# Second-half down-projection of three layers: six of eight output blocks as three seven-product pairs

### What does this kernel compute?

```python
D_FF = ((8 * D_MODEL // 3 + 255) // 256) * 256      # 2816

def swiglu_ffn(x, w_in, w_out):
    g, u = jnp.split(x @ w_in, 2, axis=-1)
    return (jax.nn.silu(g) * u) @ w_out
...
        xp = xp + swiglu_ffn(rmsnorm(xp, ffn_norms[i]), *ffn_params[i])
        xs = xs + swiglu_ffn(rmsnorm(xs, ffn_norms[i]), *ffn_params[i])
```

### Which lines change?

In layers 0, 1 and 2 the second half's down-projection keeps its first two output blocks (66 matmuls each) and computes the other six as three pairs. A pair takes seven products over the first 8 tiles of depth (84 matmuls) and plain products over the other three (36 matmuls), 120 in place of 132. During the first two blocks GpSimd adds h_hi and h_lo into one tensor, VectorE builds four sums of it, ScalarE and VectorE split them; they lie over the sums of the up-projection's input, so this begins once the last up pair has read those. The weights of the pairs get sums, splits and loads of their own, and the results are combined by VectorE in PSUM slots that all three pairs share. The second half of the last layer and all first halves stay as they were. The loops over blocks in these three stretches become straight code. In the gated-attention mixer two semaphores are merged into one.

```diff
+H_SUM_AT, T_DVE, T_ACT = (0, 3, 7, 11), 32, 12
+DOWN_PAIRS = (2, 4, 6)
+KX = FH - XT
...
+                sb("ffn_front2", [P, 4 * HALF], F32, c)
+                hq, hs = (sb(n, [P, 4, KQ, HALF], F32, c) for n in ("ffn_h_whole", "ffn_h_sums"))
...
-            pair = aux if u % 2 == 0 and (hf or u) else slot
+            pair = aux if hf != "down" and u % 2 == 0 and (hf or u) else slot
...
+            def t_half(i, q):
+                act.wait_ge(s_tdve, T_DVE * i + 16 + H_SUM_AT[q] + 3)
+                act.activation(one4(FF["t_hi"], q), one4(FF["hs"], q), ACT.Copy).then_inc(s_tact, 1)
+            def project_seven(i, b0):
...
+                split(b0 + 1, 1 - p0, FH)
+                t_half(i, 0)
+                t_half(i, 1)
+                hi_sums(pairs[0], b2, None)
+                hi_more_sums(pairs[0], b2, None)
+                x_ready(0)
+                t_half(i, 2)
+                t_half(i, 3)
+                hi_extra(pairs[0], b2)
+                hi_a11(pairs[0], b2, None)
+                hi_rest(pairs[0], b2)
+                x_ready(1)
+                for j in range(1, 3):
...
+            def down_middle(at, b):
+                n, cd = s_no[at], up_banks(at[1], at[2], b % 2)[0]
+                dve.wait_ge(s_pr, 4 * n + 4)
+                dve.wait_ge(s_out7, 5 * n + 2)
+                dve.wait_ge(s_xd, XT * (2 * at[0] + 1) + DOWN_PAIRS[at[2]])
+                dve.tensor_tensor(FF["y"][:, 1:3, :], cd[:, :, 0:HALF], down_u2[:, :].unsqueeze(1).broadcast_to([P, 2, HALF]),
+                                  ALU.add).then_inc(s_free, 1)
...
+            def down_ends(at, b):
+                n, ab = s_no[at], up_banks(at[1], at[2], b % 2)[1]
+                dve.wait_ge(s_mm, b + 2)
+                dve.wait_ge(s_out7, 5 * n + 3)
+                dve.tensor_tensor(FF["y"][:, 3, :], ab[:, 1, 0:HALF], down_v[:, :], ALU.add).then_inc(s_out7, 1)
+                dve.tensor_tensor(FF["y"][:, 0, :], ab[:, 0, 0:HALF], rstd[:, 0:HALF], ALU.mult).then_inc(s_free, 1)
...
+            def h_sum(i, q):
+                at, hq, tq = T_DVE * i + 16 + H_SUM_AT[q], FF["hq"][:, :, q, :], FF["hs"][:, :, q, :]
+                dve.wait_ge(s_hx, XT * i + 2 * q + 2)
+                dve.tensor_tensor(tq[:, 0:2, :], hq[:, 0:4:3, :], hq[:, 1:2, :].broadcast_to([P, 2, HALF]),
+                                  ALU.subtract).then_inc(s_tdve, 1)
+                dve.wait_ge(s_tdve, at + 1)
+                dve.scalar_tensor_tensor(tq[:, 2, :], hq[:, 3, :], -1.0, tq[:, 0, :], ALU.mult, ALU.subtract).then_inc(s_tdve, 1)
+                dve.wait_ge(s_tdve, at + 2)
+                dve.scalar_tensor_tensor(tq[:, 3, :], tq[:, 2, :], -1.0, hq[:, 2, :], ALU.mult, ALU.subtract).then_inc(s_tdve, 1)
+            def h_sum_low(i, q):
+                dve.wait_ge(s_tact, T_ACT * i + 8 + q + 1)
+                dve.tensor_tensor(one4(FF["t_lo"], q), one4(FF["hs"], q), one4(FF["t_hi"], q).bitcast(F32),
+                                  ALU.subtract).then_inc(s_tdve, 1)
...
+            def project_seven(i, b0):
+                p0, norm = b0 % 2, norm_after(i, "down1")
+                b2, pairs = b0 + DOWN_PAIRS[0], [(i, "down", j) for j in range(len(DOWN_PAIRS))]
+                def add(m, b):
+                    dve.wait_ge(s_mm, b + 1)
+                    if m:
+                        dve.wait_ge(s_xd, XT * (2 * i + 1) + m)
+                    dve.tensor_tensor(FF["y"][:, 0:2, :], slot[b % 2][:, :, 0:HALF], halves(rstd[:, :]), ALU.mult).then_inc(s_free, 1)
+                    dve.wait_ge(s_free, b + 1)
+                    dve.tensor_tensor(one(x, m), FF["g"], one(x, m), ALU.add).then_inc(s_xd, 1)
+                def low(m):
+                    xg_split(m, norm, m + split_tiles(i, "down1"))
+                split(b0 + 1, 1 - p0, FH)
+                h_sum(i, 0)
+                h_sum(i, 1)
+                h_sum_low(i, 0)
+                w_sums(pairs[0], b2)
+                add(0, b0)
+                h_sum(i, 2)
+                h_sum_low(i, 1)
+                h_sum(i, 3)
+                h_sum_low(i, 2)
+                h_sum_low(i, 3)
+                lo_sums(pairs[0], b2)
+                lo_more_sums(pairs[0], b2, 2)
+                low(0)
+                lo_extra(pairs[0], b2)
+                add(1, b0 + 1)
+                lo_a11(pairs[0], b2, 3)
+                lo_rest(pairs[0], b2)
+                low(1)
+                c_plus_d(pairs[0], p0)
+                a_plus_b(pairs[0], p0)
+                w_sums(pairs[1], b2 + 2)
+                lo_sums(pairs[1], b2 + 2)
+                lo_a11(pairs[1], b2 + 2, 2)
+                lo_more_sums(pairs[1], b2 + 2, 3)
+                down_middle(pairs[0], b2)
+                down_ends(pairs[0], b2)
+                lo_rest(pairs[1], b2 + 2)
+                lo_extra(pairs[1], b2 + 2)
+                down_adds(pairs[0], b2)
+                c_plus_d(pairs[1], p0)
+                low(2)
+                low(3)
+                a_plus_b(pairs[1], p0)
+                w_sums(pairs[2], b2 + 4)
+                lo_sums(pairs[2], b2 + 4)
+                lo_a11(pairs[2], b2 + 4, 2)
+                lo_more_sums(pairs[2], b2 + 4, 3)
+                down_middle(pairs[1], b2 + 2)
+                down_ends(pairs[1], b2 + 2)
+                lo_extra(pairs[2], b2 + 4)
+                lo_rest(pairs[2], b2 + 4)
+                down_adds(pairs[1], b2 + 2)
+                c_plus_d(pairs[2], p0)
+                low(4)
+                low(5)
+                a_plus_b(pairs[2], p0)
+                split(b0 + 8, p0, next_k(i, "down1"))
+                down_middle(pairs[2], b2 + 4)
+                down_ends(pairs[2], b2 + 4)
+                down_adds(pairs[2], b2 + 4)
+                low(6)
+                last_square(norm_no(i, "down1"))
+                low(7)
...
+                def rest_of(to, which, half, start):
+                    hi, lo = of_h(XT, half)
+                    for t, of, first in ((xg_hi, hi, True), (xg_hi, lo, False), (xg_lo, hi, False)):
+                        for k in range(KX):
+                            ins = pe.matmul(to, extra(t)[:, which, k, :], of(k), start=(start and first and k == 0),
+                                            stop=(t is xg_lo and k == KX - 1), skip_group_check=True)
+                    return ins
+                third = 3 * n + (3 if j else 2)
+                pe.wait_ge(s_free, b - 1)
+                pe.wait_ge(s_tdve, T_DVE * i + 32)
+                pe.wait_ge(s_wh, 3 * n + 1)
+                times(c, slots[0], *of_t(0), True, (s_wl, 3 * n + 1))
+                times(d_, slots[1], *of_t(1), True, (s_wl, 3 * n + 1)).then_inc(s_pr, 1)
+                pe.wait_ge(s_wh, third)
+                pe.wait_ge(s_free, b)
+                times(b_, slots[2], *of_t(2), True, (s_wl, third)).then_inc(s_mm, 1)
+                pe.wait_ge(s_wh, 3 * n + 3)
+                times(a, slots[4], *of_h(0, 0), True, (s_wl, 3 * n + 3)).then_inc(s_pr, 1)
+                pe.wait_ge(s_out7, 5 * n + 1)
+                times(c, slots[3], *of_h(KQ, 1), False, (s_wl, 3 * n + 3)).then_inc(s_pr, 1)
+                pe.wait_ge(s_hi, b + 2)
+                pe.wait_ge(s_lo, b + 2)
+                rest_of(c, 0, 1, False)
+                times(d_, slots[5], *of_t(3), False, (s_lo, b + 2))
+                rest_of(d_, 1, 0, False).then_inc(s_pr, 1)
+                pe.wait_ge(s_out7, 5 * n + 2)
+                times(a, slots[6], *of_h(KQ, 0), False, (s_lo, b + 2))
+                rest_of(a, 0, 0, False)
+                rest_of(b_, 1, 1, True).then_inc(s_mm, 1)
+            def project_seven(i, b0, ready):
+                p0, hi, lo = b0 % 2, FF["h_hi"], FF["h_lo"]
+                mm_block(b0, p0, FH, hi, lo, ready=ready, free=b0 - 2)
+                whole_block(b0 + 1, 1 - p0, FH, hi, lo, free=b0 - 2)
+                for j in range(len(DOWN_PAIRS)):
+                    seven_of_down(i, j)
...
+            def whole_h(i):
+                pool.wait_ge(s_pr, 4 * s_no[i, 1, FH - 1] + 4)
+                for q in range(KQ):
+                    for half, k in ((0, q), (2, q + KQ)):
+                        pool.wait_ge(s_hlo, (2 * i + 1) * FH + k + 1)
+                        pool.tensor_tensor(FF["hq"][:, half:half + 2, q, :], halves(one(FF["h_hi"], k)).bitcast(F32),
+                                           halves(one(FF["h_lo"], k)).bitcast(F32), ALU.add).then_inc(s_hx, 1)
...
```

More of the change, by code:

```diff
@@ L178, in up_plan @@
                     n += 1
+        for j in range(len(DOWN_PAIRS) if i < layers - 1 else 0):
+            number[i, "down", j], buffer[i, "down", j] = n, "BA"[j % 2]
+            n += 1
     return number, buffer, h_count
@@ L206, in encoder_step @@
         x = sb("x", [P, XT, TOK])
+        with ExitStack() as front:
+            sb("xg_hi_front", [P, (XT - 2) * TOK + 2 * KX * P], F32, front)
+            down_v = sb("down_v", [P, HALF], F32, front)
         xg_hi = sb("xg_hi", [P, XT, TOK], F32R)
```

(157 more changed lines are left out.)

34 lines of the change are left out of this document (19 added, 15 removed).

### Where does the old version spend its time?

How to read it: one execution, slowest core, us unless ns; L and a number is a source line. 1 busy time by engine, 2 the same in 40 slices (tenths; PEclk the granted TensorE clock), 3 DMA queues, 4 the chain that set the end, 5 groups by cost and what they waited for, 6 DMA issues and landing times.

```text
span 2533.5 us, 48131 instructions
## 1 busy us (share of the span) xinstructions
PE 2515.2 (99%) x19925; PEld 2451.7 (97%) x19925; DVE 1748.0 (69%) x2579; ACT 1206.0 (48%) x1823; POOL 166.5 (7%) x180
## 2 busy tenths in 40 slices
PE   8999999999999999999999999999999999999998
PEld 8999999999988899999998899999999999999998
DVE  6555994984555599489557557948955565984973
ACT  5454651543555465245245545524534544642543
POOL 2101000001000010000122110000011101000001
PEclk9999999999999999999999999999999999999999
DMA  4222333332433233333222233332322223333332
GB/s 120 71 78 84 100 102 91 101 97 78 120 97 108 75 108 97 97 94 96 86 67 74 72 92 90 103 100 85 97 81 86 72 70 90 110 89 93 105 90 78
DMA packets 443890, 230.68 MB, mean 91 GB/s; under 512 B 17092, under 2 KB 440736, under 8 KB 443696
## 3 DMA queue, kind: packets, MB, share of 16 engines
q1 hardware_dynamic: 442048, 226.90, 31.2%
q10 hardware_dynamic: 1200, 0.59, 0.1%
q0 software_dynamic: 448, 0.45, 0.1%
HBM read 219.03 MB, written 8.87 MB: 90 GB/s over the span
## 4 chain that ended last, share of the span: by engine, by line
PE 95%; DVE 2%; issue 2%; ACT 0%; DMA 0%; POOL 0%; SPq 0%; DVEq 0%; ACTq 0%; POOLq 0%
PE slot L2388 32%; PE slot L2431 21%; PE aux L2900 6%; PE aux L2895 6%; PE aux L2897 6%; PE slot L2900 5%; PE slot L2895 5%; PE slot L2897 5%; PE aux L2347 2%; PE aux L2793 1%; PE aux L2556 1%; PE aux L2799 1%; PE aux L2705 1%; PE aux L2643 1%; PE aux L2571 1%
## 5 line engine op out<-in xcount | busy, mean ns | idle before, releaser
L765 ACT ACTIVATE w_hi<-raw 128x1024 fp32r<-128x1024 f32 (+3 forms) x207 | 239.5, 1157 | 270.1 <-PE slot L2431 136.7
L2388 PE MATMUL slot<-xg_hi,w_hi 128*128 128x272 f32 x1664 | 361.1, 298 | 2.9 <-DVE w_lo L1466 2.9
L2388 PE MATMUL slot<-xg_hi,w_lo 128*128 128x272 f32 x1664 | 343.9, 288 | 0.0
L2388 PE MATMUL slot<-xg_lo,w_hi 128*128 128x272 f32 x1664 | 343.8, 288 | 0.0
L1466 DVE TENSOR_TENSOR w_lo<-raw,w_hi 128x1024 fp32r<-128x1024 f32 (+4 forms) x207 | 282.5, 1365 | 67.1 <-ACT w_hi L765 65.1
L2388 PEld LDWEIGHTS slot<-xg_hi,w_hi 128*128 128x128 f32 x1664 | 260.8, 189 | 13.8 <-issue 6.9
L2388 PEld LDWEIGHTS slot<-xg_lo,w_hi 128*128 128x128 f32 x1664 | 261.4, 188 | 0.0
L2388 PEld LDWEIGHTS slot<-xg_hi,w_lo 128*128 128x128 f32 x1664 | 260.5, 189 | 0.0
L2107 DVE TENSOR_TENSOR ffn_y<-slot,rstd 128x544 f32<-128x544 f32 x56 | 40.6, 725 | 193.9 <-PE slot L2431 177.7
L2997 POOL TENSOR_TENSOR sq_sum<-sq_sum,sq_x 128x544 f32<-128x544 f32 x48 | 67.9, 1415 | 1608.4 <-ACT sq_x L783 1608.1
L2431 PE MATMUL slot<-h_hi,w_hi 128*128 128x272 f32 x1078 | 150.0, 287 | 0.0
(11 more groups left out here) (409 smaller groups left out, 5758.4 us busy)
## 6 DMA issues: line engine op xcount, KB each, us to landing
raw<-in_l_ffn_w_out_dram SPq DMA_DIRECT2D x64, 704.0 KB, 4.6
raw<-in_l_ffn_w_in_dram SPq DMA_DIRECT2D x52, 512.0 KB, 5.0
raw<-in_l_gla_w_in_dram SPq DMA_DIRECT2D x47, 512.0 KB, 3.8
ffn_raw_b<-in_l_ffn_w_in_dram SPq DMA_DIRECT2D x88, 256.0 KB, 3.4
ffn_raw_b<-in_l_ffn_w_in_dram SPq DMA_DIRECT2D x44, 512.0 KB, 5.3
raw<-in_l_ffn_w_in_dram SPq DMA_DIRECT2D x72, 256.0 KB, 3.3
raw<-in_l_att_w_qkv_dram SPq DMA_DIRECT2D x24, 512.0 KB, 3.7
raw<-in_l_lru_w_in_dram SPq DMA_DIRECT2D x24, 512.0 KB, 3.8
```

Source lines behind the costliest of these rows:

```text
L765: act.activation(w_hi[par][:, 0:kt, :], raw[par][:, 0:kt, :], ACT.Copy).then_inc(s_hi, 1)
L2388: ins = pe.matmul((slot[par] if bank is None else bank)[:, hf, 0:HALF], w[par][:, k, :], a[:, k0 + k, hf * HALF:(hf + 1) * HALF], start=(k ...
```

### How fast was the old version?

| what | value |
|---|---|
| time, median of 3 runs | 2535.23 us (2534.95 to 2535.63) |
| the profiled execution | 2535.75 us, span 2533.5 us |
| PE busy | 2515.2 us, 99% |
| DVE busy | 1748.0 us, 69% |
| ACT busy | 1206.0 us, 48% |
| POOL busy | 166.5 us, 7% |
| PE in the chain that ended last | 95% |
| granted TensorE clock, 40 slices | at full speed in each |
| window 445 to 553 us (second-half up pairs, first layer) | PE busy 108.00, DVE 104.01, ACT 59.61 us |
| window 572 to 612 us (down blocks, first layer) | PE busy 40.00, DVE 19.79, ACT 12.85, POOL 6.84 us |

### What did the forecast say?

The prediction took TensorE, busy 99% of the span, as the bound. Its terms, -13.5 + 3 x 6.5 + 1.5 = +7.5 us, gave 2543 us, range 2531 to 2550.

### Did it help?

New time over old: 1.0161, so slower.

| kernel | time, median | ratio to before, 95% interval | span of the profiled run |
|---|---|---|---|
| before | 2535.23 us (2534.95 to 2535.63) | | 2533.5 us |
| after | 2575.74 us (2574.72 to 2578.44) | 1.0161 (1.0148 to 1.0174) | 2573.0 us |

What follows compares the result with a forecast made beforehand.

Steps and rivals of the forecast that it cites:

- waits ahead of and in the first pairs: TensorE waiting for VectorE before the first pair and its third product: 3 x 6.5 us over the three layers.
- The saving: Down-projection pairs: 12 matmuls dropped from each of nine pairs, 108 x 0.125 = 13.5 us, all on the path.
- VectorE's queue ahead of the first pair: Between last up pair and first down pair: 16.9 us of VectorE work, ready near 579.2; TensorE stands about 5 us.
- GpSimd's eight adds: Ahead of the first pair: at 1.4 us as adds of squares take, they end before VectorE needs the last.
- VectorE's read of the second PSUM slot: First pair's third product: read done about 583.9, TensorE there at 582.3, so another 1.5 us of waiting.
- "No large wait": Later pairs: about 14 us of VectorE work against 15 us of TensorE, so no large wait.
- x that comes late behind the down-projection: At the end x comes in two blocks at once and later: perhaps 1.5 us in all, mostly ahead of the last layer.

### Why was the prediction wrong?

The forecast was 2543 us (2531 to 2550), slower, from -13.5 us of matmuls, +19.5 us of waits ahead of and in the first pairs and +1.5 us of late x. The direction held, and TensorE's largest waits came where the forecast put them; but it left out that GpSimd slows VectorE, and the size was off by 33 us. The account below takes each layer's down-projection from its first matmul to the next layer's first (65.66 us before, 76.4 after), and then what lies behind it.

- **The main cause of the outcome** is TensorE's wait for the sums of h, 10.5 us in each of three layers, 31.6 us together. Over half of it came of GpSimd's adds, which slow VectorE: with them gone the wait was 4.8 us. With all work for those sums left out, the down-projection took 62.6 us in place of 76.4 and the kernel 2534.8 us, 41 us less than with it. Nearly all of the other 3.3 us in a layer stands right behind the wait: the next 24 matmuls took 5.1 us in place of 3.0, and the fifth product waited 0.9 us for a sum of VectorE.
- **The saving, -13.5 us: right.** A plain block takes 65.66 / 8 / 66 = 0.124 us for a matmul, and 108 of them are gone: 13.4 us.
- **VectorE's queue ahead of the first pair, forecast 5 us in each layer: right, by itself.** The forecast had 16.9 us of VectorE work from the split to the last low part. With GpSimd's adds replaced by copies on ScalarE it ran from 562.05 to 578.88, 16.8 us, and TensorE waited 4.81 us.
- **The step that failed: GpSimd's eight adds were taken to be free, "at 1.4 us", as long as they ended before VectorE needed the last.** They did end in time (569.7; the fourth sum, which reads the last of them, began at 579.95). But while they ran, VectorE's instructions with two SBUF inputs took 2.51 us in place of 1.62, or 1.60 in place of 0.43. Taking GpSimd out gave back 5.67 us in each layer, 17.0 us in all, about half of the miss, with a VectorE program that was otherwise the same. The trace of the kernel before had the sign: the same VectorE instruction alone, and then beside an add of GpSimd (DVE, then POOL, kernel before):

```profile
569.29 0.78 DVE L1478 SCALAR_TENSOR_TENSOR xg_lo<-x,vec_a,xg_hi  x1 [1.52 <-ACT xg_hi L768]
...
577.58 1.22 DVE L1478 SCALAR_TENSOR_TENSOR xg_lo<-x,vec_a,xg_hi  x1 [1.50 <-ACT xg_hi L768]
```

```profile
576.85 1.37 POOL L2997 TENSOR_TENSOR sq_sum<-sq_sum,sq_x 128x544 f32<-128x544 f32 x1 [322.88 <-ACT sq_x L783]
```

- **VectorE's read of the second PSUM slot, for which the third product of the first pair waits, forecast 1.5 us: right in size.** With GpSimd out of the way the third product started at 583.56; 24 matmuls at 0.124 us behind 578.98 would have ended at 582.0. In that run the slow clock stretches the 24 matmuls over the same time, so it does not show the wait by itself. With 80 extra matmuls in the long wait of the changed kernel, which kept the clock at 2.4 GHz, TensorE stood 1.22 us for the slot read.
- **"No large wait" behind those two, down to the end of the third pair: too low, by some 3 us in each layer.** With the adds moved to ScalarE the down-projection takes 70.77 us, where 492 matmuls at 0.124 us, the 4.8 and the 1.6 us make 67.6. The fifth product of the first pair stands 1.31 us for a sum of VectorE. The VectorE instruction just ahead of that sum, a low part of x, took 1.88 us beside an add of squares on GpSimd (584.95 to 587.13), where it takes 0.78 alone: the same effect again. The third pair stands 0.87 us for its shared slot, and it does so (0.88 us) even without any sums of h, where the down-projection is 1.4 us above its 61.2 us of matmuls. VectorE was busy there for 12.5, 14.8 and 11.8 us of the three pairs' 15.0, 16.0 and 15.1 us, so small delays can use up the slack; which of them did was not tried. In all 3 x 3.1 = 9.3 us of the miss.
- **x that comes late behind the down-projection, forecast 1.5 us: 7.8 us.** From the next layer's first matmul to its own second-half down-projection, the three parts took 1.28, 2.56 and 3.98 us longer than in the kernel before. The last pair delivers two blocks of x at once, the sum of squares comes 1.0, 1.0 and 2.5 us late for TensorE, and in the second and third the granted clock then fell to half for 3.4 us, which costs about half of that. That is 6.3 us of the miss. It is only read from the traces; no run took it out alone.

The sum on the profiled runs: 7.5 us forecast + 17.0 + 9.3 + 6.3 = 40.1, less 0.7 us by which the first down-projection starts earlier, is 39.4 against 2573.0 - 2533.5 = 39.5 us.

So the 13.4 us saved would be lost even with the sums of h free: without them the three down-projections gain 3 x 3.1 = 9.3 us on the kernel before, and the parts behind them lose 2.8, 2.5 and 4.0 us, each with its 3.4 us at half clock.

### What carries over to other kernels?

Work put on an idle GpSimd is not free while VectorE is on the path: before counting it as hidden, look in the trace for the same VectorE instruction with and without GpSimd beside it, and price the whole overlap at the longer time. Here a VectorE instruction with two SBUF inputs took up to 1.17 us more, and GpSimd's own adds took 13.88 us in place of 11.0. When TensorE is the bound, list what VectorE must finish between the last use of the old operand and the first use of the new one; here, even with GpSimd out of the way, 16.8 us of VectorE work stood between the split at 562.05 and the first pair, and TensorE's plain blocks covered 12.1 us of it (to 574.17). The wait that was left, 4.8 us, took all of the 4.5 us saved in a layer. And take the engine named at the end of a wait as a candidate only: the program says which counts the instruction waits for, and a run in which the instruction starts ahead of the named one settles it.

### What did the runs show of the hardware?

- While GpSimd adds in SBUF, VectorE's instructions with two SBUF inputs and GpSimd's adds take turns, each for a whole instruction. From the first layer of the changed kernel, DVE and then two of POOL's eight adds:

```profile
564.14 2.51 DVE L1583 TENSOR_TENSOR w_lo<-raw,w_hi 128x1408 fp32r<-128x1408 f32 x1 [0.19 <-ACT w_hi L819]
566.57 1.89 DVE L2355 TENSOR_TENSOR ffn_h_sums<-ffn_h_whole 128x544 f32<-128x544 f32 x1
```

```profile
565.13 2.75 POOL L3417 TENSOR_TENSOR ffn_h_whole<-h_hi,h_lo 128x544 f32<-128x544 f32 x1
...
567.84 1.85 POOL L3417 TENSOR_TENSOR ffn_h_whole<-h_hi,h_lo 128x544 f32<-128x544 f32 x1
```

  VectorE's split ends at 566.65, and the add beside it at 567.88, 1.23 us later. The sum ends at 568.46, 0.58 us behind that add, and the next add at 569.69, again 1.23 us behind the sum. Each distance is 0.14 us less than the instruction takes alone (1.37 us for the add, 0.72 us for the sum), so each waited for nearly the whole of the other. All seven slowed VectorE instructions of this time end about 0.30 us (272 elements a row), 0.58 us (544) or 1.48 us (1408) behind the end of an add, in all three layers. So the eight adds took 13.88 us in place of 8 x 1.37 = 11.0, and no delay of VectorE was over 1.17 us, less than one add. The Trainium skill (SBUF — State Buffer, "Summary: rules for kernel authors") says that of a VectorE instruction with two SBUF inputs and a GpSimd instruction that reads SBUF, the one that comes second is blocked until the first has finished. These rows agree.
- TensorE's granted clock fell from 2.4 to 1.2 GHz at 578.5 us, 4.8 us after its matmuls had stopped at 573.7, and rose at 588.7, 4.5 us after they began again at 584.2 (first layer of the changed kernel).
- A much shorter pause can be followed by the low clock too. In the first two layers of the changed kernel and of its three variants, TensorE waits 1.0 us for the sum of squares and then has ten one-column matmuls. The clock fell for 3.4 us behind five of these eight places (both of the kernel with no sums of h) and not behind the other three (among them the first of the changed kernel). With the low clock the part behind the down-projection was 2.5 to 2.8 us longer than before, without it 1.0 to 1.5 us.
- A slow clock of 10.2 us in the first layer, and of 13.7 us in the second, had no price where the matmuls that it slowed ran into a wait for VectorE: the two down-projections took 76.44 and 76.46 us with it, and 76.46 us each with 80 extra matmuls in the wait that kept the clock at 2.4 GHz.
